# A transformer layer on eight cores: convolution pipelined over two token blocks, merge of the attention groups in two steps, later sample steps

## The diff under test

In the convolution, a step `c` is cut in two. Its H copy on ScalarE and its product on VectorE are done in place; the three taps and the product with B are kept until after the next product, or after VectorE's part of the next other step (ScalarE does its first tap ahead of its part of such a step). The taps have two tiles in turn, and the two overlapping columns between token blocks are copied by a step of their own. The merge `MG` is cut into maxima and differences (`MG`), exponentials (`ME`) and weights (`M2`); the last two are placed in the next attention unit. The last group's maxima are kept in an own tile `nm`, so their writer waits for the merge's differences instead of its GpSimd part. The number `SAM_FROM`, which places the first sample step, goes from 14 to 24.

```diff
+        nm = ar.alloc(F32, 2, 2, 4)
...
-        SAM_FROM, SAM_TAIL = 14.0, 30.0
+        SAM_FROM, SAM_TAIL = 24.0, 30.0
...
-            groups += [[("PT", u - 1), ("S", u), ("RB", v)], [], [("PV", u - 1)] + ([("MG", v - 1)] if v >= 1 else []), [("YT", v - 2)] if v >= 2 else []]
-        groups += [[("PT", 23)], [("PV", 23), ("MG", 7), ("YT", 6)], [], [], []]
+            groups += [[("PT", u - 1)] + ([("ME", v - 2)] if v >= 2 else []) + [("S", u)], [("M2", v - 2)] if v >= 2 else [],
+                       [("RB", v), ("PV", u - 1), ("MG", v - 1)], [("YT", v - 2)] if v >= 2 else []]
+        groups += [[("PT", 23), ("ME", 6)], [("M2", 6), ("PV", 23), ("MG", 7)], [("ME", 7), ("YT", 6)], [("M2", 7)], [], [], []]
...
+            due = None
             for x in L:
+                if due and x[0] != "c":
+                    act_c(*due)
+                    due = None
...
-                elif x[0] == "MG":
+                elif x[0] == "ME":
                     v = x[1]
-                    act.wait_ge(S["mg"], 6 * v + 2)
+                    act.wait_ge(S["mg"], 7 * v + 3)
                     act.activation(w3, w3, AF.Exp).then_inc(S["mga"], 1)
...
-                    act_c(*x[1:])
+                    _, i, bi = x
+                    act_hs(6 * i + bi + 1, ("cH", i, bi), BLOCKS[bi][1])
+                    if due:
+                        act_c(*due)
+                    due = (i, bi)
+                    if bi == NB - 1:
+                        act_c(*due)
+                        due = None
...
+        def m_tile(u):
+            return OS[u % 3][:, :, 260:264] if u < 16 else nm[:, u % 2]
...
-                    act.activation(P[:, blk, h, :], bank[:, 256 * blk:256 * blk + 256], AF.Exp, bias=o_tile(u)[:, blk, 260 + h:261 + h], scale=SCALE).then_inc(S["ex"], 1)
+                    act.activation(P[:, blk, h, :], bank[:, 256 * blk:256 * blk + 256], AF.Exp, bias=m_tile(u)[:, blk, h:h + 1], scale=SCALE).then_inc(S["ex"], 1)
...
         def act_o(u):
             g, _ = u_info(u)
+            if u >= 18:
+                act.wait_ge(S["mgp"], 5 * (u - 18) + 5)
             for blk in range(2):
                 key = ("PV", u, blk)
...
+        def act_hs(m, key, n):
+            if m >= 2:
+                act.wait_ge(S["uu"], m - 1)
+            act.wait_ge(S["mm"], B.end(key))
+            act.copy(hsb[m % 2][:, 0:n], ps[B.bank(key)][:, 0:n]).then_inc(S["hs"], 1)
...
         def act_c(i, bi):
-            t0, n = BLOCKS[bi]
-            hk = 6 * i + bi + 1
             k = NB * i + bi
-            if hk >= 2:
-                act.wait_ge(S["uu"], hk - 1)
-            act.wait_ge(S["mm"], B.end(("cH", i, bi)))
-            act.copy(hsb[hk % 2][:, 0:n], ps[B.bank(("cH", i, bi))][:, 0:n]).then_inc(S["hs"], 1)
-            act.wait_ge(S["uu"], hk + 1)
-            if k > 0:
-                act.wait_ge(S["yc"], k)
-            if t0 >= TP:
+            c0 = ct[k % 2]
+            act.wait_ge(S["uu"], 6 * i + bi + 2)
+            if k >= 2:
+                act.wait_ge(S["yc"], k - 1)
+            if bi == 4:
+                n = TS
                 act.wait_ge(S["us"], i + 1)
-                act.activation(ct[0][:, 0:n].rearrange("p (n t) -> p n t", t=8), us[:, :, 0:8], AF.Copy, scale=cw[:, 3 * i:3 * i + 1]).then_inc(S["c0"], 1)
+                act.activation(c0[:, 0:n].rearrange("p (n t) -> p n t", t=8), us[:, :, 0:8], AF.Copy, scale=cw[:, 3 * i:3 * i + 1]).then_inc(S["c0"], 1)
                 if i > 0:
                     act.wait_ge(S["mm"], B.end(("cU", i - 1)))
                 act.copy(ust.rearrange("p (n j) -> p n j", j=2), us[:, :, 8:10]).then_inc(S["ust"], 1)
             else:
-                act.activation(ct[0][:, 0:n], ux[bi % 2][:, 0:n], AF.Copy, scale=cw[:, 3 * i:3 * i + 1]).then_inc(S["c0"], 1)
+                if bi > 0:
+                    act.wait_ge(S["halo"], 3 * i + bi)
+                act.activation(c0, ux[bi % 2][:, 0:512], AF.Copy, scale=cw[:, 3 * i:3 * i + 1]).then_inc(S["c0"], 1)
...
-                    dve_merge(x[1])
+                    dve_merge_max(x[1])
+                elif x[0] == "M2":
+                    dve_merge_weights(x[1])
...
-                    dve_c(*x[1:])
+                    dve_u(*x[1:])
+                    if due:
+                        dve_c(*due)
+                    dve_halo(*x[1:])
+                    due = x[1:]
+                    if x[2] == NB - 1:
+                        dve_c(*due)
+                        due = None
...
+                if due and x[0] != "c":
+                    dve_c(*due)
+                    due = None
...
-                dve.wait_ge(S["mgp"], 5 * (u - 18) + 5)
+                dve.wait_ge(S["mg"], 7 * (u - 18) + 3)
...
-                dve.tensor_scalar(o[:, :, 260 + 2 * pair:262 + 2 * pair], row[:, :, 2 * pair:2 * pair + 2], -SCALE, None, ALU.mult).then_inc(S["st"], 1)
+                dve.tensor_scalar(m[:, :, 2 * pair:2 * pair + 2], row[:, :, 2 * pair:2 * pair + 2], -SCALE, None, ALU.mult).then_inc(S["st"], 1)
...
-        def dve_merge(v):
+        def dve_merge_max(v):
             o = O3[v % 2]
-            m = 6 * v
             b4 = o[:, :, :, 260:264]
+            w4 = w3.rearrange("p (g j h) -> p g j h", g=3, j=2)
+            m3 = mgm.rearrange("p (j h) -> p j h", j=2)
+            own = nm[:, v % 2]
+            dve.wait_ge(S["d_rb%d" % (v % 2)], 32 * (v // 2 + 1))
+            dve.wait_ge(S["st"], 4 * (v + 16) + 4)
+            if v > 0:
+                dve.wait_ge(S["mgp"], 5 * (v - 1) + 3)
+            dve.tensor_tensor(m3, b4[:, 1], b4[:, 2], ALU.min).then_inc(S["mg"], 1)
+            dve.wait_ge(S["mg"], 7 * v + 1)
+            dve.tensor_tensor(m3, m3, own, ALU.min).then_inc(S["mg"], 1)
+            dve.wait_ge(S["mg"], 7 * v + 2)
+            dve.tensor_tensor(w4[:, 0], m3, own, ALU.subtract)
+            dve.tensor_tensor(w4[:, 1], m3, b4[:, 1], ALU.subtract)
+            dve.tensor_tensor(w4[:, 2], m3, b4[:, 2], ALU.subtract).then_inc(S["mg"], 1)
+
+        def dve_merge_weights(v):
+            o = O3[v % 2]
+            m = 7 * v
             l4 = o[:, :, :, 0:260].rearrange("p g j (h e) -> p g j h e", h=4)[:, :, :, :, 64]
             w4 = w3.rearrange("p (g j h) -> p g j h", g=3, j=2)
...
-            dve.tensor_reduce(m3, b4.rearrange("p g j h -> p j h g"), AX.X, ALU.min).then_inc(S["mg"], 1)
-            dve.wait_ge(S["mg"], m + 1)
-            for g in range(3):
-                i = dve.tensor_tensor(w4[:, g], m3, b4[:, g], ALU.subtract)
-            i.then_inc(S["mg"], 1)
             dve.wait_ge(S["mga"], v + 1)
...
+        def dve_u(i, bi):
             t0, n = BLOCKS[bi]
-            k = NB * i + bi
-            hk = 6 * i + bi + 1
-            kC, kB = ("cC", i, bi), ("cB", i, bi)
-            dve.wait_ge(S["mm"], B.end(kC))
-            dve.wait_ge(S["hs"], hk + 1)
+            m = 6 * i + bi + 1
+            kC, kH = ps[B.bank(("cC", i, bi))], hsb[m % 2]
+            dve.wait_ge(S["mm"], B.end(("cC", i, bi)))
+            dve.wait_ge(S["hs"], m + 1)
             if t0 >= TP:
                 v3 = lambda a: a.rearrange("p (n t) -> p n t", t=8)
                 if i > 0:
                     dve.wait_ge(S["ust"], i)
-                dve.tensor_tensor(us[:, :, 2:10], v3(ps[B.bank(kC)][:, 0:n]), v3(hsb[hk % 2][:, 0:n]), ALU.mult).then_inc(S["uu"], 1)
-                s1, s2 = us[:, :, 1:9], us[:, :, 2:10]
-                c0, c1 = v3(ct[0][:, 0:n]), v3(ct[1][:, 0:n])
-                dve.wait_ge(S["us"], i + 1)
+                dve.tensor_tensor(us[:, :, 2:10], v3(kC[:, 0:n]), v3(kH[:, 0:n]), ALU.mult).then_inc(S["uu"], 1)
             else:
                 if i > 0 and bi == 1:
                     dve.wait_ge(S["mm"], B.end(("cT", i - 1)))
-                m = dve.tensor_tensor(ux[bi % 2][:, 2:2 + n], ps[B.bank(kC)][:, 0:n], hsb[hk % 2][:, 0:n], ALU.mult)
-                if bi < 3:
-                    m = dve.tensor_tensor(ux[(bi + 1) % 2][:, 0:2], ps[B.bank(kC)][:, n - 2:n], hsb[hk % 2][:, n - 2:n], ALU.mult)
-                m.then_inc(S["uu"], 1)
+                dve.tensor_tensor(ux[bi % 2][:, 2:2 + n], kC[:, 0:n], kH[:, 0:n], ALU.mult).then_inc(S["uu"], 1)
+
+        def dve_halo(i, bi):
+            if bi < 3:
+                dve.wait_ge(S["uu"], 6 * i + bi + 2)
+                if bi > 0:
+                    dve.wait_ge(S["c0"], NB * i + bi)
+                    dve.wait_ge(S["cv"], 2 * (NB * i + bi))
+                dve.tensor_copy(ux[(bi + 1) % 2][:, 0:2], ux[bi % 2][:, 512:514]).then_inc(S["halo"], 1)
+
+        def dve_c(i, bi):
+            t0, n = BLOCKS[bi]
+            k = NB * i + bi
+            kB = ("cB", i, bi)
+            c0 = ct[k % 2]
+            if t0 >= TP:
+                s1, s2 = us[:, :, 1:9], us[:, :, 2:10]
+                c0 = c0[:, 0:n].rearrange("p (n t) -> p n t", t=8)
+                dve.wait_ge(S["us"], i + 1)
+            else:
                 s1, s2 = ux[bi % 2][:, 1:1 + n], ux[bi % 2][:, 2:2 + n]
```

(58 more changed lines are left out.)

## The program it belongs to

```python
z = jnp.einsum('btd,dn->btn', x, w_in)
gb, gc, hc = z[..., 0:512], z[..., 512:1024], z[..., 1024:1536]
u = gc * hc
u_pad = jnp.concatenate([conv_prev, u], axis=1)          # two rows of state ahead
y = conv_w[0]*u_pad[:, 0:t] + conv_w[1]*u_pad[:, 1:t+1] + conv_w[2]*u_pad[:, 2:t+2]
yc = gb * y
# three head groups, window 128 and dilation 1, 4, 16; each gives o_g and lse_g
wts = softmax(stack(lse_g)); ya = sum_g wts[g] * o_g
gates = sigmoid(z[..., -2048:] + b_gate)
mixed = gates[..., :1024] * (yc @ w_conv_out) + gates[..., 1024:] * (ya @ w_attn_out)
x1 = layer_norm(alpha * x + mixed @ w_o)
x2 = layer_norm(alpha * x1 + square(relu(x1 @ w_up)) @ w_down)
```

## The kernel as it stood

| what | before |
|---|---|
| time, median of 3 runs | 1282.12 us (1281.91 to 1284.36) |
| time of the profiled execution | 1287.8 us |
| its span on the slowest core | 1286.8 us |
| busy TensorE / VectorE / ScalarE / GpSimd | 1124.2 / 701.0 / 448.9 / 267.1 us |
| 301 to 506 us (convolution and last attention units) | TensorE busy 145.1 of 205 us |
| 506 to 685 us (gates and sample steps) | TensorE busy 174.42 of 179 us, clock 0.98, DMA share 0.91 |
| 685 to 808 us (output projection, first norm) | TensorE busy 107.31 of 123 us, DMA share 0.55 |
| 808 to 1220 us (MLP) | TensorE busy 395.25 of 412 us, clock 0.98, DMA share 0.96 |

### Profiler output for the unedited kernel

One profiled execution on the slowest core, in us unless ns is written; L12 is line 12 of the kernel. 1 busy time (PEld: TensorE's weight loads), 2 busy tenths in 40 slices (PEclk: granted clock), 3 DMA queues, 4 the chain that ended last, 5 costly groups with the idle time before them and its releaser, 6 DMA issues.

```text
span 1286.8 us, 22500 instructions; the slowest of 8 cores (1268.8 to 1286.8 us)
## 1 busy us (share of the span) xinstructions
PE 1124.2 (87%) x7256; PEld 573.9 (45%) x7256; DVE 701.0 (54%) x1233; ACT 448.9 (35%) x908; POOL 267.1 (21%) x248
## 2 busy tenths in 40 slices
PE   4989998875787786999999898999999999989593
PEld 1647674452343342444544444444444444434241
DVE  2454557733665753534537875736455463726287
ACT  0214454453233332332423667041322314033242
POOL 4453323301322332000001443000000000002144
PEclk9999999997887887999999999999999999999797
DMA  9966767899959749979985752999999999999722
GB/s 160 189 125 156 165 159 130 182 176 195 164 115 177 134 89 166 159 141 159 168 156 170 212 148 56 147 161 165 163 161 161 160 161 164 165 161 161 204 98 115
DMA packets 59284, 199.50 MB, mean 155 GB/s; under 512 B 6338, under 2 KB 18882, under 8 KB 53668
## 3 DMA queue, kind: packets, MB, share of 16 engines
q0 software_dynamic: 17344, 70.82, 38.4%
q1 hardware_dynamic: 26768, 103.31, 36.5%
q10 hardware_dynamic: 15060, 23.93, 6.3%
HBM read 249.12 MB, written 106.89 MB: 277 GB/s over the span
## 4 chain that ended last, share of the span: by engine, by line
DMA 41%; PE 37%; DVE 8%; issue 5%; ACT 5%; POOL 2%; ACTq 0%; DVEq 0%; SPq 0%; POOLq 0%
DMA kv2048s<-c 30%; PE ps L604 17%; PE ps L638 4%; PE ps L868 3%; PE ps L885 3%; PE ps L848 2%; PE ps L755 2%; DMA osc<-arena 2%; DMA k2048p<-arena 2%; DMA arena<-wao 2%; PE ps L662 2%; DMA knew<-arena 2%; DMA arena<-kv 1%; ACT arena L997 1%; ACT arena L1103 1%
## 5 line engine op out<-in xcount | busy, mean ns | idle before, releaser
L604 PE MATMUL ps<-arena 128*128 128x512 bf16 (+3 forms) x1824 | 351.2, 349 | 41.3 <-DMA arena<-xmt 19.7
L604 PEld LDWEIGHTS ps<-arena 128*128 128x128 bf16 x1824 | 162.1, 101 | 219.5 <-issue 87.5
L868 PE MATMUL ps<-arena 128*128 128x512 bf16 (+1 forms) x1280 | 244.6, 350 | 14.0 <-ACT arena L1144 12.8
L885 PE MATMUL ps<-arena 128*128 128x512 bf16 x1088 | 240.0, 381 | 6.7 <-DMA arena<-wdn 3.8
L868 PEld LDWEIGHTS ps<-arena 128*128 128x128 bf16 x1280 | 115.6, 99 | 137.8 <-issue 20.0
L1144 ACT ACTIVATE arena<-ps 128x512 f32<-128x512 f32 (+1 forms) x160 | 82.3, 529 | 249.7 <-PE ps L868 249.2
L1455 DVE TENSOR_TENSOR arena<-ps,arena 128x512 f32<-128x512 f32 x204 | 139.7, 690 | 49.5 <-PE ps L885 25.9
L885 PEld LDWEIGHTS ps<-arena 128*128 128x128 bf16 x1088 | 106.2, 98 | 134.5 <-issue 10.0
L1443 DVE TENSOR_TENSOR arena<-arena 128x512 bf16<-128x512 f32 (+1 forms) x80 | 50.9, 636 | 176.5 <-ACT arena L1144 176.5
L997 ACT ACTIVATE arena<-ps,arena 128x256 bf16<-128x256 f32 x192 | 75.3, 475 | 112.5 <-DVE arena L1258 99.8
L1358 DVE TENSOR_TENSOR arena<-ps,arena 128x512 f32<-128x512 f32 x64 | 41.4, 686 | 100.9 <-PE ps L755 87.5
(11 more groups left out here) (133 smaller groups left out, 1108.9 us busy)
## 6 DMA issues: line engine op xcount, KB each, us to landing
kv2048s<-c SPq DMA_DIRECT2D x64, 1020.0 KB, 24.9
arena<-kv POOLq DMA_DIRECT2D x24, 1024.0 KB, 18.2
kv512s<-c SPq DMA_DIRECT2D x16, 1008.0 KB, 13.2
arena<-xm ACTq DMA_DIRECT2D x17, 512.0 KB, 6.2
y<-arena SPq DMA_DIRECT2D x17, 512.0 KB, 2.6
arena<-wup POOLq DMA_DIRECT2D x8, 1024.0 KB, 21.4
arena<-wdn POOLq DMA_DIRECT2D x8, 1024.0 KB, 20.2
osc<-arena ACTq DMA_DIRECT2D x16, 264.0 KB, 7.9
```

What stands on the lines that cost most here:

```text
L604: m = pe.matmul(ps[B.bank(key)][:, 0:n], w[:, kc, :], xsrc[:, kc, tok], start=(kc == 0), stop=(kc == KC - 1))
L868: m = pe.matmul(ps[B.bank(x)][:, 0:n], wup_t[G % 2][:, kc, fi * 128:(fi + 1) * 128], x1B[bi][:, kc, :], start=(kc == 0), stop=(kc == KC - 1))
L885: m = pe.matmul(ps[B.bank(key)][:, :], hid[sl % 2][bi][:, fi, tt % 4 * 128:tt % 4 * 128 + 128], wdn_t[sl % 2][:, fi, hf * 512:(hf + 1) * 512],
```

## On the chip

Run time went up by 0.69%.

The changed kernel takes 1291.31 us (median of 4 runs, 1289.92 to 1292.45) against 1282.01 us for the kernel before: the ratio is 1.0069, with a 95% interval of 1.0041 to 1.0097. It is slower by 0.4 to 1.0%. The forecast was 1262 us.

The account below looks back on a forecast made before the run. Between about 301 and 506 us no engine is full; TensorE, with most of the work, is held by hand-overs in order. Gains of 23 + 4 less 7 give 20 us, so 1262 us, range 1243 to 1280 us.

Parts of the forecast that it names:

- the later sample steps: Convolution stage: placing them later by 10 us of planned cost removes about 10 of TensorE's 12.2 us wait for first keys.
- the held-back taps and the own tile: Convolution and merge maxima: fewer waits on VectorE, ScalarE and GpSimd give back about half of 27.8 us, 13 us.
- the clock: Convolution stage: some of TensorE's low granted clock may go with the gaps, a gain of 4 us or so.
- the merge in two steps: Attention merge in the convolution stage: its weights come shortly before ScalarE's read-back, which waits for GpSimd; costs TensorE 7 us.
- The late weights: Merge weights before ScalarE's read-back: ScalarE stands some 2 us in each of six units, about half reaching TensorE, 7 us.
- The transfers that this stage pushes together: Convolution stage: they have room later, from 685 to 808 us, where queues are busy for 0.55 of the time.
- The rival named in the forecast: ScalarE stands 6.64 us in each of seven units, all reaching TensorE: about 1301 us; slower by over 0.2% had 0.11.

## Looking back

### Why the prediction was wrong

The forecast was 1262 us, faster; the kernel became slower, 1291.31 against 1282.01 us (ratio 1.0069).

**The main cause is where the change puts the merge's parts, not the splitting of it.** With the same code, own tile and new operations included, but the parts and the read-back in their old places in the order, the ratio to the kernel before was 0.9933 (0.9904 to 0.9962) instead of 1.0069. The two ratios are from different sets of runs, each against the kernel before in its own set (1291.53 and 1282.01 us); on one chip, the same code took 1282.76 us with all parts in the old places and 1291.77 us with the read-back late and the weights partly late. With the two-step merge alone on the kernel before, the ratio was 1.0076; with all of the change but the merge, 0.9975. By the medians over the cores the gate stage began at 500.1 us before, at 506.4 us in the changed kernel, and at 488.0 us with the parts in the old places. An engine takes its steps in the order of the list, so a step that waits holds up all that follow, needed or not. The Trainium skill says so in "PSUM — Partial Sum Buffer", section "Engine vs sequencer instructions": the queues of ScalarE, VectorE and GpSimd are strictly first in, first out. The trace agrees: ScalarE stood for 8.74 us until GpSimd's merge ended, and took up the copy of an attention result only behind the read-back.

**The step of the forecast that failed is the gain.** The sum had 27 us of gain (10 from the later sample steps, 13 from the held-back taps and the own tile, 4 from the clock) against 7 us for the merge in two steps. All of the change but the merge gave 3.1 us (1280.51 against 1283.64 us), and the merge in two steps alone cost 9.8 us (1293.42 against 1283.64 us). So some 24 of the 29 us between forecast and measurement are gain that did not come, most of it the 17 us for taps, tile and clock, and some 3 us are a merge priced too low. Even with the 7 us of the forecast for the merge, a gain of 3.1 us would have left the kernel slower.

Point by point:

- *The late weights make ScalarE stand ahead of the read-back, some 2 us in each of six units, half of it felt, 7 us.* The mechanism was right and the term was too small. ScalarE stood 29.6 us in 5 waits, 5.9 us each in the mean and 11.9 us at most. The GpSimd part takes 6.7 us (361.92 to 368.63 us), and VectorE came to the weights ahead of it late itself, after 5.36 us of waiting for a copy on ScalarE. The transposes waited for the same GpSimd part too (8.0 us, and 14.2 us with the merge alone), which the sum had left out. Placing the weights one group earlier removed the transposes' wait, left 1.6 us of ScalarE's, and brought the ratio to 1.0006, about 0.6% under that of the change (the two are from different sets of runs, each against the kernel before).
- *Nothing was put down for the read-back.* This term was missing from the sum. The change moves it from the first to the third group of a unit, while the maxima that need it stay in the third group of the next: six groups of lead became four. It also moves the issue into a stretch where the landing takes longer: the pair of transfers that landed in at most 11.4 us before took up to 35.07 us, more than any read-back of the kernel before (28.4 us). VectorE stood 12.41 us for it and TensorE 12.18 us behind VectorE. With the weights early but the read-back still late, that wait stayed (14.2 us of TensorE); with the weights and the read-back back in their places it was gone. The difference of those two kernels, on one chip, was 1.0006 to 0.9933, about 9 us. Their weights differ in place as well, so not all of this is shown to be the read-back; TensorE's other waits in the two differ by less than 6 us a line.
- *Later sample steps give 10 us back.* The wait of 12.2 us for the first keys did go, but alone this gave 1279.27 against 1283.64 us (0.9966), 4.4 us. By the medians over the cores, the first matmul of the gates' convolution output came at 492.3 instead of 500.1 us, but the gate stage from there on took 185.6 instead of 180.3 us: 7.8 us won, 5.3 us given back. The stage did not take up more work for it: TensorE was busy in it for 175.8 us, before 175.0 us, with as many matmuls. What grew is its idle time. Reached earlier, the stage waits in part for its own transfers: TensorE stood 0.4 to 6.0 us for the next gate weights, over the eight cores, and not at all before. The sum had counted a wait as time and not asked what the engine waits for next.
- *The held-back taps and the own tile bring 13 us, and the clock 4 us.* The pipelined convolution alone brought nothing: 1.0020 (1.0000 to 1.0041). So the mechanism was there on VectorE, but it was not what held TensorE. VectorE's wait ahead of the second tap fell from 15.5 to 7.3 us, but its wait for ScalarE's copy of H stayed (21.6 and 21.9 us), its wait for the same copy ahead of the two-column product that opens a channel block grew (10.2 to 14.7 us), and TensorE's waits for the product with B, now a step later, grew from 16.8 to 22.4 us. The copy of H itself waited for TensorE's projection (24.1 and 22.6 us), which the pipelining doesn't shorten. That this wait and the bank that is held longer took back the gain is read from the waits; no run separates them. The granted clock from 301 to 500 us was 0.83 before and in the changed kernel, with TensorE busy for 143.74 and 137.98 us of it: the gaps had not gone.
- *The own tile.* With it and the parts of the merge in the old places, VectorE's maxima no longer wait for GpSimd (7.2 us before), and the ratio is 0.9933 against 0.9975 with the old merge. The intervals overlap, so a gain of the tile is not shown; a cost of it that would explain the loss is ruled out. In the changed kernel the wait only went elsewhere: the first operation of the next merge stood 9.0 us for GpSimd, before not at all.
- *The transfers that this stage pushes together have room in the output projection stage.* This held: the output projection stage was as long as before (117.3 us by the medians over the cores, both times), and the MLP's second matmuls, from first to last, took 460.1 us, before 463.2 us. The transfer that did cost time was the read-back, within the convolution stage.

The three parts alone sum to -0.34 + 0.20 + 0.76 = 0.62%, near the measured 0.69%; with an interval of 0.2 to 0.3% on each, no effect of one part on another is seen. The rival named in the forecast, ScalarE standing the whole 6.64 us, was the right one in kind: the waits came to 5.9 us each in the mean, in 5 waits where it had seven. It was priced at 1301 us; the whole slower side had a chance of 0.11. It did not name the read-back, nor that the gain might not come.

### What to carry to other kernels

Where every engine walks one list, splitting a step cost nothing here (0.9933), and moving the parts did: it changes the lead of everything that waits for them. Before moving one, write down for each waiter how many steps lie between it and what it waits for, before and after, transfers included, and price the wait by the longest landing in the trace and not by the median (28.4 against 11.5 us before), with room on top, since a transfer issued at another time can take longer still (35.07 us here). A wait removed ahead of a stage is worth only what that stage doesn't wait again for transfers of its own. And an engine's wait that goes is not time won until the engine that sets the time waits less: VectorE's wait for the tap halved, and TensorE waited no less.

### What the runs showed of the hardware

Small VectorE operations became long next to GpSimd's merge. From the changed kernel's timeline, the maxima of a merge and a tap beside GpSimd (which ran from 361.92 to 368.63 us but for short gaps):

```profile
362.55 1.34 DVE L1387 SCALAR_TENSOR_TENSOR arena<-arena 128x512 f32<-128x512 f32 x1
364.00 0.69 DVE L1390 TENSOR_TENSOR arena<-ps,arena 128x512 bf16<-128x512 f32 x1
...
366.17 1.06 DVE L1311 TENSOR_TENSOR arena<-arena 128x8 f32<-128x8 f32 x1
...
367.42 1.24 DVE L1314 TENSOR_TENSOR arena<-arena 128x8 f32<-128x8 f32 x1
```

The operations of 8 elements took 1.06 and 1.24 us, and 0.17 and 0.16 us in the merge at 312 us, when GpSimd was idle; the tap took 1.34 us where its median is 0.75 us. The multiply with one input from PSUM kept its 0.69 us. The Trainium skill, "SBUF — State Buffer", section "SBUF: two separate sides", has a port pair that a GpSimd instruction reading SBUF and a VectorE instruction with two SBUF inputs can't use at once: the one that starts first holds it for its whole length. The durations fit that: the operation of L1311 ran until 367.23 us, and GpSimd's sum beside it (1.27 us from 365.94 us) ended at 367.21 us. The change puts the maxima of one merge right behind the weights of the last, so that the two meet; what that costs was not measured apart. The taps met GpSimd before as well (up to 1.57 us there).
